# Weight conversions, staging and the short last block of an eight-core streaming encoder, rearranged

### Which function is being tuned?

```python
def mixer(h, ...):
    p = einsum("btd,de->bte", h, w_in)              # 1024 -> 2560
    a_val, a_gate, g_b, g_c, v = split(p)           # 512 columns each
    a = a_val * sigmoid(a_gate)
    a, new_a = causal_dwconv(a, hist_a, conv_a_w)   # 31 taps
    a = silu(layer_norm(a + conv_a_b, ln_g, ln_b))
    u, new_b = causal_dwconv(g_c * v, hist_b, conv_b_w)   # 3 taps
    return einsum("bte,ed->btd", concat([a, g_b * u]), w_out), new_a, new_b

def swiglu(h, w_gate_up, w_down):
    g, u = split(einsum("btd,df->btf", h, w_gate_up))     # 2816 each
    return einsum("btf,fd->btd", silu(g) * u, w_down)

x = x + rms_norm(mixer(rms_norm(x, norm_mix_pre)), norm_mix_post)
y = x + rms_norm(swiglu(rms_norm(x, norm_ffn_pre), ...), norm_ffn_post)
# outputs: y and the last 30 and 2 rows of both convolutions' inputs
```

### What was edited?

It has these parts. (1) The casts of the first half of `w_down` are issued on the GpSimd queue after those of `w_out`, and no longer name `("h", 2)` as read. (2) A gate/up piece is kept at its second or third conversion, not at its first or second; `NLATE`, the number of blocks that take the next input late, is 3. (3) `mixT` is a fifth staging area in block 0's D. (4) Blocks of at most 256 frames put gate and up in one PSUM bank. (5) The last block multiplies by the norm's gain before the statistics are ready, and writes each pair of 128 frames as soon as it is done; the block before it writes at j = 8 and 12 of the last D, the last block's transposes are issued at step 1 of E's second half, its convolution starts one phase later, and block 0's layer norm steps start one step earlier.

```diff
--- before.py
+++ after.py
@@ -266,6 +266,8 @@
             return h_t[:, 2 * k:2 * k + 2, :].rearrange("p t d -> p (t d)"), [("h", 2 * k), ("h", 2 * k + 1)]
         if kind == "xnT":
             return xnT[:].rearrange("p c t -> p (c t)").bitcast(F32), [("xnT", t) for t in range(4)]
+        if kind == "mixT":
+            return mixT[:].rearrange("p c t -> p (c t)").bitcast(F32), [("mixT", c) for c in range(8)]
         if kind == "xn":
             return xn_all[:].rearrange("p t d -> p (t d)").bitcast(F32), [("xn", t) for t in range(4)]
         bf, k = k // 2, k % 2
@@ -373,7 +375,7 @@
                 turn = self.turn.get(kind, {}).get(idx, 0)
                 if kind == "gu":
                     self.turn.setdefault(kind, {})[idx] = turn + 1
-                self.extra[n] = convert(kind, idx, slot, kind == "in" or turn >= (idx // 2 + 1) % 2, n)
+                self.extra[n] = convert(kind, idx, slot, kind == "in" or turn >= 1 + (idx // 2 + 1) % 2, n)
             else:
                 if kind != "gu":
                     flush_stores()
@@ -890,23 +892,26 @@
             q = j % 2
             if q == 0:
                 pg, pu = W.get("gu", j), W.get("gu", j + 1)
-            pb = PS.alloc_pair()
-
-            def _mm(e, pg=pg, pu=pu, pb=pb, q=q):
+            small = N <= 256
+            pb = PS.alloc1() if small else PS.alloc_pair()
+            outs = [bank(pb)[:, 0:N], bank(pb)[:, N:2 * N]] if small else [bank(pb, N), bank(pb + 1, N)]
+            prs = [("ps", pb)] if small else [("ps", pb), ("ps", pb + 1)]
+
+            def _mm(e, pg=pg, pu=pu, outs=outs, q=q):
                 ins = None
                 for gu, pc in enumerate((pg, pu)):
                     wv = pc[0].rearrange("p (dc e) -> p dc e", dc=NDC)
                     for dc in range(NDC):
-                        ins = e.matmul(out=bank(pb + gu, N), lhsT=wv[:, dc, q * 128:(q + 1) * 128], rhs=hnT[:, dc, 0:N],
+                        ins = e.matmul(out=outs[gu], lhsT=wv[:, dc, q * 128:(q + 1) * 128], rhs=hnT[:, dc, 0:N],
                                        start=(dc == 0), stop=(dc == NDC - 1))
                 return ins
-            P.op("pe", _mm, reads=pg[1] + pu[1] + [("hnT", t) for t in range(b.TT)], writes=[("ps", pb), ("ps", pb + 1)])
+            P.op("pe", _mm, reads=pg[1] + pu[1] + [("hnT", t) for t in range(b.TT)], writes=prs)
             sg, sg_r = new_tmp()
-            P.op("act", lambda e, pb=pb, sg=sg: e.activation(out=sg[:, 0:N], in_=bank(pb, N), func=AF.Silu),
-                 reads=[("ps", pb)], writes=[sg_r])
-            P.op("dve", lambda e, pb=pb, sg=sg, j=j: e.tensor_tensor(out=actT[:, j, 0:N], in0=bank(pb + 1, N), in1=sg[:, 0:N], op=ALU.mult),
-                 reads=[("ps", pb + 1), sg_r], writes=[("actT", j)])
-            PS.release(pb, pb + 1)
+            P.op("act", lambda e, outs=outs, sg=sg: e.activation(out=sg[:, 0:N], in_=outs[0], func=AF.Silu),
+                 reads=[prs[0]], writes=[sg_r])
+            P.op("dve", lambda e, outs=outs, sg=sg, j=j: e.tensor_tensor(out=actT[:, j, 0:N], in0=outs[1], in1=sg[:, 0:N], op=ALU.mult),
+                 reads=[prs[-1], sg_r], writes=[("actT", j)])
+            PS.release(*[r[1] for r in prs])
             if q == 1:
                 W.done(2)
             yield
@@ -937,14 +942,31 @@
             W.done(1)
             yield
         ss, ss_r = new_st4()
+        jks = []
         for tt in range(b.TT):
             jk, jk_r = new_tmp()
             P.op("act", lambda e, tt=tt, jk=jk: e.activation(out=jk[:], in_=bank(banks[tt]), func=AF.Square,
                                                             scale=1.0 / 32.0, accum_out=ss[:, tt:tt + 1]),
                  reads=[("ps", banks[tt])], writes=[ss_r, jk_r])
+            jks.append(jk_r)
             if half == 0:
                 P.op("act", lambda e, tt=tt: e.activation(out=cv_ext[:, tt, 2:514], in_=bank(banks[tt]), func=AF.Copy),
                      reads=[("ps", banks[tt]), ss_r], writes=[("bbody", tt)])
+        if b is blocks[-1]:
+            if half == 0:
+                b.fg = {}
+            for tt in range(b.TT):
+                if half == 0:
+                    src, src_r = cv_ext[:, tt, 2:514], ("bbody", tt)
+                else:
+                    src, src_r = bank(banks[tt]), ("ps", banks[tt])
+                t, t_r = new_tmp(pin=True)
+                P.op("dve", lambda e, src=src, t=t: e.tensor_tensor(
+                    out=t[:], in0=src, in1=gb_t[1][:, half * 512:half * 512 + 512], op=ALU.mult),
+                    reads=[src_r, ("gb", 1), jks[tt]], writes=[t_r])
+                b.fg[tt, half] = (t, t_r)
+            if half == 1:
+                PS.release(*banks)
         if half == 0:
             b.ss0 = (ss, ss_r)
             PS.release(*banks)
@@ -998,9 +1020,19 @@
                 add(u, 1)
                 add(u, 0)
                 yq.append((b, u))
-            if allfirst:
-                put_y()
             yield
+
+    def final_epi(b):
+        r4, r4_r = b.er4
+        for tt in range(b.TT):
+            for half in (1, 0):
+                t, t_r = b.fg[tt, half]
+                hv = b.h[:, tt, half * 512:(half + 1) * 512]
+                P.op("dve", lambda e, t=t, hv=hv, tt=tt: e.scalar_tensor_tensor(
+                    out=hv, in0=t[:], scalar=r4[:, tt:tt + 1], in1=hv, op0=ALU.mult, op1=ALU.add),
+                    reads=[t_r, r4_r, hres(b, tt)], writes=[hres(b, tt)])
+            yq.append((b, tt))
+            put_y()
 
     def step(g, n=1):
         for _ in range(n):
@@ -1018,7 +1050,7 @@
     W = Ring(seq)
 
     none = iter(())
-    NLATE = 2
+    NLATE = 3
 
     def run(fs):
         for f in fs:
@@ -1087,7 +1119,6 @@
         W.done(4)
         phase0_tr(b1)
         cast_stage([("h", 0), ("h", 2)])
-        prep_dn(0, [("h", 2)])
         pe_conv(pbk[3], 3, PET[3][:10])
         step(conv, 31)
         aux = []
@@ -1100,6 +1131,7 @@
             if c == 1:
                 cast_stage(None)
         prep_out([("actT", 8)])
+        prep_dn(0, [])
         set_pool([("h", 1), ("act", 0), ("act", 1), ("xnT", 0), ("act", 0)], ["act"])
         W.limit = 12
         W.fill()
@@ -1143,7 +1175,7 @@
         p2_chunk(b1, 3, P2b)
         step(b1.conv, 3)
         LATE[0] = 3
-        set_pool(pool_of("D", b0))
+        set_pool(pool_of("D", b0) + [("mixT", 0)], ["act", "act", "act", "pool"])
         W.done(3)
         W.lag = 3
         for tt in range(b0.TT):
@@ -1170,6 +1202,8 @@
                     phase_tail(b, "b")
                 if b is None:
                     step(epi)
+                    if j in (8, 12):
+                        put_y()
                 step(conv, 8 if early else 4)
                 if early and j >= 16:
                     if j == 16:
@@ -1203,21 +1237,22 @@
                 drain(ln)
                 run(phaseB(b))
             for j, _ in enumerate(phaseE_half(cur, 1)):
-                if j >= (3 if i == 0 else 1):
+                if j >= (2 if i == 0 else 1):
                     step(ln)
-                if early and j >= 3 and j - 3 < b.TT:
-                    hn_tr(b, j - 3)
+                if early and j == 1:
+                    for tt in range(b.TT):
+                        hn_tr(b, tt)
                 if b is not None and not early and b.last and j == 3:
                     phase_tail(b, "a")
                 if nb is not None and j == 3:
                     load_cache(nb)
             drain(ln)
+            if b is None:
+                final_epi(cur)
+                continue
             epi = phaseE_epi(cur, nb is None)
             if nb is None:
                 step(epi)
-                if b is None:
-                    drain(epi)
-                    put_y()
                 continue
             for _ in phaseA1p1(nb):
                 step(epi)
@@ -1237,7 +1272,7 @@
                     run(btail)
                     for tt in range(4):
                         hn_tr(b, tt)
-                step(nb.conv, (0, 2, 3, 3)[c])
+                step(nb.conv, 0 if nb is blocks[-1] else (0, 2, 3, 3)[c])
                 if c == 2:
                     set_pool(pool_of("D", b))
             if not nb.last:
```

### What does the profiler show before the change?

The page is one execution under the profiler, slowest core; times in us unless marked ns, Lnnn a source line. Parts: engine busy times, 40 slices in busy tenths (PEclk is TensorE's granted clock), DMA queues, the critical chain, the costliest instruction groups (busy, mean ns, idle before and its releaser), DMA issues.

```text
span 2886.8 us, 43809 instructions; the slowest of 8 cores (2868.3 to 2886.8 us)
## 1 busy us (share of the span) xinstructions
PE 2784.0 (96%) x12961; PEld 1285.4 (45%) x12961; DVE 2324.4 (81%) x3534; ACT 1104.2 (38%) x1936; POOL 474.7 (16%) x555
## 2 busy tenths in 40 slices
PE   6699999999999999999999999999999999999997
PEld 3244444444444444444444444444444444445445
DVE  7677787897969798896979788896979789796922
ACT  5276555324252333324242333425243332424231
POOL 2044332111020211101030111111020111101000
PEclk9899999999999999999999999999999999999999
DMA  8969588556546555655546555655646565544446
GB/s 240 207 138 297 178 263 248 190 169 189 172 153 202 174 176 168 190 169 174 185 152 197 163 196 163 194 168 160 201 157 190 168 190 168 176 164 143 168 133 226
DMA packets 304097, 531.11 MB, mean 184 GB/s; under 512 B 141572, under 2 KB 192404, under 8 KB 303865
## 3 DMA queue, kind: packets, MB, share of 16 engines
q1 hardware_dynamic: 289052, 492.53, 54.4%
q10 hardware_dynamic: 7933, 27.92, 3.2%
q0 software_dynamic: 6880, 7.87, 2.3%
HBM read 452.87 MB, written 57.54 MB: 177 GB/s over the span
## 4 chain that ended last, share of the span: by engine, by line
PE 90%; DMA 4%; DVE 2%; ACT 2%; issue 2%; POOL 1%; SPq 0%; ACTq 0%; DVEq 0%; POOLq 0%
PE ps L900 41%; PE ps L932 21%; PE ps L634 18%; PE ps L839 8%; DMA ws_dn<-w_dn 1%; DMA x<-w_gu 1%; DVE ac L726 1%; ACT ring L336 1%; DMA h<-w_gu 1%; PE ps L787 1%; PE ps L785 1%; DMA ring<-ws_gu 0%; DMA x<-x_p 0%; POOL ring L339 0%; DVE h L979 0%
## 5 line engine op out<-in xcount | busy, mean ns | idle before, releaser
L726 DVE SCALAR_TENSOR_TENSOR ac<-a_ext,pT,ac 128x512 f32<-128x512 f32 (+1 forms) x2004 | 1343.1, 732 | 10.9 <-ACT ac L712 1.0
L900 PE MATMUL ps<-hnT,ring 128*128 128x512 bf16 (+1 forms) x5984 | 1270.0, 375 | 24.9 <-DVE ac L726 5.1
L900 PEld LDWEIGHTS ps<-hnT,ring 128*128 128x128 bf16 x5984 | 588.1, 98 | 702.5 <-issue 40.0
L932 PE MATMUL ps<-ring,actT 128*128 128x512 bf16 x2904 | 632.5, 379 | 0.0
L634 PE MATMUL ps<-xnT,ring 128*128 128x512 bf16 (+1 forms) x2560 | 548.6, 376 | 11.4 <-DVE a_ext L651 5.7
L905 ACT ACTIVATE tmp<-ps 128x512 f32<-128x512 f32 (+1 forms) x374 | 216.4, 581 | 867.7 <-PE ps L900 598.2
L932 PEld LDWEIGHTS ps<-ring,actT 128*128 128x128 bf16 x2904 | 284.3, 98 | 346.9 <-issue 8.6
L634 PEld LDWEIGHTS ps<-xnT,ring 128*128 128x128 bf16 x2560 | 252.3, 99 | 302.8 <-issue 20.6
L907 DVE TENSOR_TENSOR actT<-ps,tmp 128x512 bf16<-128x512 f32 (+1 forms) x374 | 249.9, 669 | 76.1 <-ACT tmp L905 70.5
L760 POOL COPY a_ext<-a_ext 128x30 f32<-128x30 f32 x52 | 165.0, 3202 | 560.5 <-DVE ac L726 560.5
L839 PE MATMUL ps<-wo,mixT 128*128 128x512 bf16 x1024 | 227.9, 382 | 2.6 <-DVE tmp L971 2.6
(11 more groups left out here) (108 smaller groups left out, 1575.2 us busy)
## 6 DMA issues: line engine op xcount, KB each, us to landing
ring<-ws_gu SPq DMA_DIRECT2D x340, 512.0 KB, 4.3
ring<-ws_dn SPq DMA_DIRECT2D x170, 512.0 KB, 3.8
ring<-ws_in SPq DMA_DIRECT2D x150, 512.0 KB, 3.4
y_p<-h SPq DMA_DIRECT2D x64, 512.0 KB, 6.1
x<-x_p ACTq DMA_DIRECT2D x48, 512.0 KB, 9.1
x<-w_gu SPq DMA_DIRECT2D x15, 1024.0 KB, 12.4
ws_gu<-ring SPq DMA_DIRECT2D x22, 512.0 KB, 12.3
ring<-ws_dn SPq DMA_DIRECT2D x34, 256.0 KB, 3.4
```

Of the source, the lines that this page charges most:

```text
L726: P.op("dve", lambda e, c=c, k=k: e.scalar_tensor_tensor(out=acv[c], in0=aview(a_ext, c, b, k, b.L, KA - 1), scalar=pT[:, c, k:k + 1], in1 ...
L900: ins = e.matmul(out=bank(pb + gu, N), lhsT=wv[:, dc, q * 128:(q + 1) * 128], rhs=hnT[:, dc, 0:N], start=(dc == 0), stop=(dc == NDC - 1))
L932: ins = e.matmul(out=bank(banks[tt]), lhsT=actT[:, fc, tt * 128:(tt + 1) * 128], rhs=sl[:, f, :], start=(fc == 0), stop=(fc == NFC - 1))
```

### How fast was the old version?

| | before |
|---|---|
| time, median of 3 | 2888.93 us (2885.0 to 2889.79) |
| profiled execution | 2888.43 us |
| its span, slowest core | 2886.8 us (cores 2868.3 to 2886.8) |
| TensorE busy | 2784.0 us, 96% |
| VectorE busy | 2324.4 us, 81% |
| ScalarE busy | 1104.2 us, 38% |
| GpSimd busy | 474.7 us, 16% |
| HBM read, written | 452.87 MB, 57.54 MB |

### What did the forecast say?

The prediction took TensorE to bound the kernel nearly everywhere, idle for about 103 of 2886.8 us. It summed 2888.9 - 15 (start) - 3 (first pass) + 7 (second and third) - 8 (tail) to about 2870 us, range 2858 to 2884.

### Did it help?

The kernel now needs 0.74% less time.

| | before | after |
|---|---|---|
| times | 2885.0, 2888.93, 2889.79 us | 2863.95, 2868.96 us |
| ratio to before, 95% interval | | 0.9926, 0.9896 to 0.9955 |
| profiled execution | 2888.43 us | 2868.96 us |
| its span, slowest core | 2886.8 us | 2867.3 us |
| its spans, mean of the cores | 2878.0 us | 2856.7 us |

The kernel became about 21 us faster, 0.74%.

The account below looks back on a forecast made before the run.

Parts of the forecast that it names:

- the start would gain about 15 us: Before block 0's D: TensorE's wait shrinks by roughly VectorE's 18.1 us wait, less for shared DMA engines: 15 us.
- block 0's D 3: First gate/up pass: lighter without stores; it lost 4 us in one stretch of 50, 3 counted as gained.
- the second and third pass would cost 7: Gate/up passes: second converts 22 pieces and stores 10, 5 us lost; third, like the old second, 2 us.
- the tail gain 8: Tail: earlier transposed input 3 us, fewer final additions 2 to 3, earlier weight loads and free PSUM banks 2.
- VectorE's 18.1 us wait: At the start: VectorE waits for copies behind ScalarE's cast of the h piece; TensorE then stands 26.9 us.
- the first 100 us of the second pass: Second gate/up pass: read as almost free of idle time, 99.06 us busy at a DMA share of 0.89.
- strongest way to the other side: Second and third pass lose some 20 us, next wait eats start's gain: about 2893 us; chance of slower 0.07.

### Why was the prediction right, and which step was wrong?

**The sum and the range.** It was predicted that the start would gain about 15 us, block 0's D 3, that the second and third pass would cost 7 and the tail gain 8, 2870 us in all, between 2858 and 2884. The kernel took 2863.95 and 2868.96 us (2888.93 before, ratio 0.9926). The main cause is the start: with the first `w_down` casts issued behind `w_out`'s and no longer booked as readers of h, and nothing else changed, block 0's gate/up matmuls began 17.8 us sooner, the kernel kept 14.4 us of that to the end of block 14's D, and the ratio was 0.9944. The second cause is the tail, 9.0 us when it was the only thing changed. The rest of the change, stores and staging, cost 3.0 us in sum (the changed kernel is 11.4 us ahead at the end of block 14's D, and not 14.4) and hides two large terms. That the sum came out is in part luck: the gains were priced at 26 us and measured 38.7 (28.9 up to block 1's D, 9.8 in the tail), the losses in between were priced at 7 and measured 17.5.

**The mechanism at the start was little more than a third right.** The prediction said that the gate/up load into the h area could not start before the casts had landed, because the casts were booked as readers of h, and that taking this order away would bring the 15 us. With only the booking taken away and the casts left in place, the start came 6.6 us sooner, not 17.8. The other 11 us came with the move of the casts, and they are DMA traffic. In the old place the casts kept the 16 DMA engines, 73.2% of whose time went to GpSimd's queue from 68 to 112 us: the gate/up piece on the chain, issued at 77.2 us, then took 34.1 us to land on core 4 (31.1 to 34.1 on the eight cores), 24.1 us (18.9 to 24.1) with the casts behind `w_out`'s, 12.2 us (11.9 to 16.9) with the casts out of the stretch. The prediction's chain showed 35.14 us of cast and 16.07 us of load in a row, and it read the order between them off the code; it did not ask how long the load would take beside the casts. Its number came out nearly right by luck: it took it from another row, VectorE's 18.1 us wait, which holds what comes of either cause. The Trainium skill, "DMA: Bandwidth & Descriptors", section "Issuing engines are not separate DMA queues", says that transfers issued by ScalarE, SyncE or GpSimd run on the same 16 DMA engines and interleave; the trace agrees, 25.5 us for the h piece beside the casts against 17.0 us behind them.

**Block 0's D gained 7.5 us, not 3.** The prediction priced only the missing stores. With the fifth staging area and stores it took 82.9 us, with the fifth area and no stores 77.6 us: 5.3 us is the missing stores. What the fifth area gave is less sure: the four kernels without it, all with stores, took 83.7 to 86.8 us, so it is 1 to 4 us. With both, TensorE idled about 0.5 us or less there on every core. The missing stores gave 3.2 us more in the stretch that follows. Block 0's layer norm step, one step earlier, was not tried alone; the stretch in which it acts was 94.3 us with it and stores, 94.8 without it.

**The second pass cost 14.3 us, not 5.** This is the term that was mis-sized most. The D phase itself lost 8.5 us: it took over the load of the first pass, 22 float32 pieces and ten stores (ten of the 22 pieces, not eleven, were stored in the first pass before), and with it a DMA share of 0.96 at 293 GB/s over 90 us, where TensorE was busy for 77.97. With the stores back in the first pass it was busy for 87.27. The prediction had seen this load in the first pass, at 4 us lost in 50, and took 5 us for a phase of 79; the same rate over the phase gives 6. The window that it read as the first 100 us of the second pass, 400 to 500 us, lies later than that: on that core block 1's D ran from 373.0 to 453.3 us. What it left out stands behind the phase, 5.8 us: the late input of block 3 is issued only after the stores at step 17. The chain has the store of 8.87 us at 413.61, then the input load of 14.98 us at 426.47; ScalarE stood 8.5 us for that load, and TensorE later waited 4.7 us for VectorE's part of block 2's layer norm. That the second wait follows from the first, by way of ScalarE's list, is argued and not shown. With stores in the first pass again, the same input load took 12.5 us, ScalarE's longest wait for it was 5.0 us, TensorE's wait 2.2 us, and the stretch was 4.8 us shorter.

**The third pass cost 2.9 us**, 2 were predicted: it became the old second pass, with 12 float32 pieces, and its D took 78.9 us, as the second pass's did before.

**Taken together the later stores lose 7 us.** With them back in the first and second pass, two late inputs again and everything else changed, the kernel took 2857.69 to 2860.72 us, block 0's D and what follows 8.5 us more and the stages from block 1's D to block 2's 16 us less. The stores were put off to a stretch in which there was no room. The forecast's "strongest way to the other side", a second and third pass that lose 20 us, was nearly the size that they lost, 17.5 us; it did not make the kernel slower, since the start was not eaten up as that way also needed.

**The tail was right.** 8 us were predicted, 9.8 us showed in the changed kernel, 9.0 with the tail alone, and with the old tail put back the changed kernel lost 9.5 us. With the transposes issued at step 1 of E's second half the 4.2 us DMA left the chain, and the stretch up to the last block's D was 3.7 us shorter in both; the final epilogue gave 2.0 and 2.5 us; the rest is PSUM banks and y writes, not separated here. The weight load on which the last block waits stayed on the chain, 13.84 us.

**What stays open.** The changed kernel has two times, 2863.95 and 2868.96 us, and the intervals of its ratio and of the one with the stores put back overlap; that the latter is faster is supported by the stages, 7.3 us at the end of block 14's D, one trace of each. What the third late input does, which went with the stores, was not tried alone. Whether the 5.8 us behind block 1's D come from the stores' bytes or from their place ahead of the input in SyncE's queue was not tried apart.

### What carries over to other kernels?

A chain that shows "cast, then load" has two readings, a booked order and a shared resource; take the order away alone before you credit it, and ask how long the second transfer takes when it runs beside the first. A transfer that must happen somewhere should go where the DMA share is low and nothing on the chain is a load; no such place was tried here, but even between busy places the choice counts: dropping the order and moving the casts were worth 14 us together, of which the order alone gave 5, and one move further lost part of it. And when a change makes one pass lighter by making the next heavier, price the next from the stretch that carries that load today, over its full length, with the transfers queued behind it included.

### What did the hardware show that was not expected?

The casts from DRAM to DRAM cost more DMA time than their bytes tell. While they ran, from 61 to 97 us in the kernel before (core 4), GpSimd's queue had 85.3% of the engines' time, and the core moved 137 GB/s:

```profile
DMA packets 4741, 4.94 MB, mean 137 GB/s; under 512 B 128, under 2 KB 4550, under 8 KB 4739
...
q0 software_dynamic: 3101, 3.27, 85.3%
```

In the changed kernel's second pass, 340 to 430 us, the same engines, nearly as full, moved 293 GB/s of plain loads and stores:

```profile
DMA packets 21320, 26.38 MB, mean 293 GB/s; under 512 B 499, under 2 KB 19698, under 8 KB 21310
...
q1 hardware_dynamic: 21310, 26.26, 95.6%
```

The trace counts a cast by the bf16 bytes that it writes (7.87 MB in all for q0, which is the size of `w_down` and `w_out` in bf16), and it reads twice as much in float32. Scaled to all of the engines' time, q0 came to 106 GB/s by what it wrote and 213 GB/s by what it read, the plain loads and stores to 305 GB/s; these are estimates from the two summaries.

The Trainium skill, "DMA: Bandwidth & Descriptors", section "Bandwidth", gives about 358 GB/s per core when both cores of an HBM domain stream; no run here came to that over such a stretch, the highest mean over 90 us was 321 GB/s, on core 7 of the changed kernel.

Two neighbouring cores of one die can lose clock for some hundred microseconds while the rest of the die keeps it, in executions whose total does not stand out: cores 6 and 7 of the run with the tail put back and cores 2 and 3 of the one with the casts moved once more, in the first 250 us, and cores 4 and 5 of the former in the tail. Core 7 and core 2 had a granted clock of 0.77 from 100 to 150 us, a mean over the stretch, with TensorE busy 46.65 us of the 50 on core 7; the two pairs began block 0's D 9 to 18 us later than the other cores of their die. Cores 4 and 5 had 0.80 and 0.81 from 2800 to 2850 us, the other cores 0.93 to 0.97, and lost 11 us in the tail. A mean over all cores would have put that on the edit.
